# The bias tables of the near heads in places of their own, loaded from tile 37 on

## The diff under test

The table of the first four near heads (bias_b0) gets the third part of the early region, which the indexer has left at tile 32; that of the last four (bias_b1) keeps the first place of the ring, and both are issued and masked earlier: load 4 at step 36.5 in place of 58 and its mask at 45 in place of 63, load 5 at 51 in place of 62.5 and its mask at 57.5 in place of 69.5. Neither load waits for scores any more. The weight ring has both single places only from tile 70 on; before, it had the one from tile 32 and the other until tile 62 and again from 70.

```diff
--- before.py
+++ after.py
@@ -137,8 +137,8 @@
 HALO = ROWS - OWN
 
 
-INDEX_END, XQ_BEGIN, A_KEYS_END, C_END, C_SOFT_END, NAT_END, SOFT_END = 32, 37, 50, 62, 64, 54, 70
-SPARE_END, MIX_END, A_END = 62, 74, 86
+XQ_BEGIN, A_KEYS_END, C_END, C_SOFT_END, NAT_END, SOFT_END = 37, 50, 62, 64, 54, 70
+MIX_END, A_END = 74, 86
 
 
 def group_of(f):
@@ -195,7 +195,7 @@
         put(26.5 + 0.3 * r, ("topk", r))
     put(33, ("hide",))
     for n, load, parts in ((0, B_HALF_END, (38.5, 39)), (1, B_HALF_END, (40, 41)), (2, 44.5, (49.5, 50.25)), (3, 48.75, (54, 55.25)),
-                           (4, 58, (63,)), (5, SPARE_END + 0.5, (69.5,))):
+                           (4, B_HALF_END + 0.5, (45,)), (5, 51, (57.5,))):
         put(load, ("bias_load", n))
         for part, at in enumerate(parts):
             put(at, ("bias_mask", n, part))
@@ -226,7 +226,7 @@
     put(OUT_AT + 5, ("ascale",))
 
     put(MIX_END, ("resid",))
-    put(SPARE_END + 2, ("pad_last",))
+    put(C_SOFT_END, ("pad_last",))
     for c in range(COLS):
         at = OUT_AT + OUT_COLS_AT + OUT_COL_TILES * (c + 1)
         turn = at + 3.25 if c < COLS - 1 else at + 2
@@ -418,7 +418,7 @@
 
     halves = both_halves(2, 3, 0)
     bias = [tensor(f"bias{n}", [2, SEQ], F32, a) for n, a in enumerate(halves)]
-    bias_b = [tensor(f"bias_b{n}", [4, B_KEYS], F32, a) for n, a in enumerate((halves[0], raw_at))]
+    bias_b = [tensor(f"bias_b{n}", [4, B_KEYS], F32, a) for n, a in enumerate((early_at + 2 * TILE, raw_at))]
     soft = [tensor(f"soft{n}", [SOFT_RING // 2, SEQ], F32, a + QUARTER // 2) for n, a in enumerate(halves)]
     soft_b = tensor("soft_b", [SOFT_RING, B_KEYS], F32, halves[0] + QUARTER // 2)
 
@@ -442,7 +442,7 @@
     wide_places += [(KEYS_END + 1, a, TILES) for a in both_halves(2, 3, 1)]
     wide_places += [(end, a, min(gated_from.get(b, TILES) for b in (a, a + TILE))) for end, a in ((A_KEYS_END, keys_at), (A_END, keys_at + 2 * TILE))]
     wide_places += [(C_SOFT_END, halves[1], TILES), (SOFT_END, halves[0], TILES)]
-    single_places = [(INDEX_END, early_at + 2 * TILE, TILES), (NAT_END, early_at + TILE, TILES), (C_END, keys_at + 4 * TILE, TILES),
+    single_places = [(SOFT_END, early_at + 2 * TILE, TILES), (NAT_END, early_at + TILE, TILES), (C_END, keys_at + 4 * TILE, TILES),
                      (MIX_END, keys_at + 5 * TILE, TILES), (SOFT_END, SPARE, TILES), (UP_AT, hi_at, TILES)]
 
 
@@ -539,7 +539,7 @@
             free.append((address, i + 1))
     left = {a: done for a, done in free[WIDE_FROM:] if a in ring_slots}
     wide_places += [(max(left[a], left[a + TILE]), a, TILES) for a in ring_slots[1:-1:2]]
-    single_places += [(left[SPARE], SPARE, SPARE_END), (left[ring_slots[-1]], ring_slots[-1], TILES)]
+    single_places += [(left[ring_slots[-1]], ring_slots[-1], TILES)]
     for i in range(WIDE_FROM, TILES, 2):
         double = min(p for p in wide_places if i + 2 <= p[2])
         singles = sorted(p for p in single_places if i + 2 <= p[2])[:2]
@@ -669,7 +669,7 @@
 
     bias_tables = [(bias[n][0:ROWS], 2 * n, 2, 0, FAR, kmask_ac, 0) for n in range(2)]
     bias_tables += [(bias[n][0:ROWS], 12 + 2 * n, 2, 0, FAR, selection, 4 * (n + 1)) for n in range(2)]
-    bias_tables += [(bias_b[n][0:ROWS], 4 + 4 * n, 4, B_SLOT, B_NEAR, kmask_ac, 10 * (n == 0)) for n in range(2)]
+    bias_tables += [(bias_b[n][0:ROWS], 4 + 4 * n, 4, B_SLOT, B_NEAR, kmask_ac, 0) for n in range(2)]
 
     B_FIRST = soft_no[8]
 
@@ -825,7 +825,7 @@
                     pool.wait_ge(logits_ready, logits_done)
                 else:
 
-                    pool.wait_ge(pair_done, SPARE_END if step[1] == 5 else B_HALF_END)
+                    pool.wait_ge(pair_done, left[SPARE] if step[1] == 5 else B_HALF_END)
                 src = bass.AP(tensor=bias_dram.tensor, offset=f0 * BIAS_SPAN + near, ap=[[1, ROWS], [BIAS_SPAN, heads], [1, SEQ - near]])
                 pool.dma_start(dst[:, :, near - s0:], src).then_inc(bias_loaded[step[1]], 16)
             elif kind == "hide":
```

## The program it belongs to

```python
def reference(x, rel_bias, ..., w_in, ..., w_out, norm2_g, w_up, conv_w, conv_b, w_down):
    # x (1, 512, 2048); w_in (2048, 4424); w_out (2048, 2048); w_up (2048, 11264); w_down (5632, 2048)
    bias_b = rel_bias[:, A_HEADS:A_HEADS + B_HEADS]        # the 8 near heads
    h = rms_norm(x, norm1_g[l])
    proj = h @ w_in[l]
    ...
    oa = diff_attention(aq, ak, av, bias_a, lam, lam_init, a_subln[l])        # 4 heads, all chunks up to the own one
    ob = sliding_window_attention(bq, bk, bv, bias_b, b_sinks[l])             # 8 heads, own chunk and the one before
    oc = dsa_attention(cq, ck, cv, ciq, cik, ciw, bias_c)                     # 4 heads, the 128 keys of highest score
    x = x + jnp.concatenate([oa, ob, oc], axis=-1) @ w_out[l]
    h = rms_norm(x, norm2_g[l])
    g, u = jnp.split(h @ w_up[l], 2, axis=-1)
    return x + (jax.nn.gelu(causal_dwconv(g, ...)) * u) @ w_down[l]

def sliding_window_attention(q, k, v, bias_tab, sinks):
    ...
    s = jnp.einsum('bcqhgd,bckhd->bchgqk', qc, kb) * scale + bias             # bias: one row of 128 keys per query and head
    s = jnp.where(valid, s, -jnp.inf)
    p = softmax over the keys and one sink per head, the sink's share dropped
```

## Where the time went without the edit

| | before |
|---|---|
| median of 3 runs | 674.89 us (674.26 to 675.11) |
| profiled execution | 676.57 us |
| its span, slowest core | 674.8 us |
| cores | 665.4 to 674.8 us |
| TensorE busy | 625.2 us, 93% |
| DMA | 202.70 MB, mean 300 GB/s |

### Its profile

How to read it: one execution, slowest core, us unless ns; L and a number is a source line. 1 busy time by engine, 2 the same in 40 slices (tenths; PEclk the granted TensorE clock), 3 DMA queues, 4 the chain that set the end, 5 groups by cost and what they waited for, 6 DMA issues and landing times.

```text
span 674.8 us, 7161 instructions; the slowest of 8 cores (665.4 to 674.8 us)
## 1 busy us (share of the span) xinstructions
PE 625.2 (93%) x2810; PEld 288.0 (43%) x2810; DVE 189.8 (28%) x413; ACT 167.7 (25%) x340; POOL 54.7 (8%) x87
## 2 busy tenths in 40 slices
PE   5999999999897999999999999999999999866776
PEld 3777678762236893223333333333333333211111
DVE  3674879736457420023100110111011101000000
ACT  5777632523244640011210111011101100000000
POOL 2000000271613020000000000000000000000000
PEclk9999999999997999999999999999999999989799
DMA  7999945689999399999999999999999999999992
GB/s 200 303 299 332 320 166 186 218 270 302 320 320 303 127 285 317 336 334 333 313 347 331 326 337 333 336 336 331 331 334 337 324 345 334 336 326 335 334 337 85
DMA packets 40908, 202.70 MB, mean 300 GB/s; under 512 B 4848, under 2 KB 11776, under 8 KB 22122
## 3 DMA queue, kind: packets, MB, share of 16 engines
q1 hardware_dynamic: 40170, 200.66, 89.8%
q0 software_dynamic: 704, 1.58, 1.1%
HBM read 201.65 MB, written 0.57 MB: 300 GB/s over the span
## 4 chain that ended last, share of the span: by engine, by line
PE 72%; DMA 17%; DVE 5%; ACT 3%; issue 1%; SPq 1%; POOL 1%; ACTq 0%; POOLq 0%; DVEq 0%
PE bank L1548 23%; PE bank L1413 15%; DMA w_two<-in_w_down 13%; PE bank L1420 6%; PE bank L1398 6%; PE bank L1399 5%; PE bank L1400 5%; PE bank L1429 3%; PE bank L1454 2%; PE bank L1719 2%; DMA x_raw<-in_xT 2%; DMA bias_b<-bias_dram 2%; PE bank L1571 1%; DVE w_lo L1137 1%; DVE natq L1179 1%
## 5 line engine op out<-in xcount | busy, mean ns | idle before, releaser
L1548 PE MATMUL bank<-w_two,x2T 128*66 128x512 f32 x320 | 140.0, 594 | 0.0
L1413 PE MATMUL bank<-w_two,gated 128*64 128x512 f32 x296 | 72.9, 624 | 21.9 <-DMA w_two<-in_w_down 21.9
L1548 PEld LDWEIGHTS bank<-w_two,x2T 128*66 128x66 f32 x320 | 43.3, 138 | 94.7 <-issue 94.6
L1369 DVE SCALAR_TENSOR_TENSOR conv<-bank,conv_par,conv 128x64 f32<-128x64 f32 x88 | 18.9, 277 | 217.2 <-ACT conv L1084 216.8
L1398 PE MATMUL bank<-w_hi,acts_hi 128*128 128x512 f32 (+2 forms) x192 | 73.0, 380 | 1.7 <-DVE w_lo L1137 1.6
L1399 PE MATMUL bank<-w_lo,acts_hi 128*128 128x512 f32 (+2 forms) x192 | 71.4, 372 | 0.0
L1400 PE MATMUL bank<-w_hi,acts_lo 128*128 128x512 f32 (+2 forms) x192 | 71.0, 370 | 0.0
L1413 PE MATMUL bank<-w_two,x2T 128*64 128x512 f32 x288 | 68.1, 602 | 0.0
L1413 PEld LDWEIGHTS bank<-w_two,gated 128*64 128x64 f32 x296 | 19.6, 140 | 72.2 <-DMA w_two<-in_w_down 38.4
L1137 DVE TENSOR_TENSOR w_lo<-w_raw,w_hi 128x1024 fp32r<-128x1024 f32 (+1 forms) x40 | 45.2, 1144 | 10.3 <-ACT w_hi L884 10.1
L884 ACT ACTIVATE w_hi<-w_raw 128x1024 fp32r<-128x1024 f32 (+1 forms) x40 | 38.4, 990 | 25.6 <-PE bank L1400 24.7
(11 more groups left out here) (230 smaller groups left out, 637.6 us busy)
## 6 DMA issues: line engine op xcount, KB each, us to landing
w_two<-in_w_up SPq DMA_DIRECT2D x76, 1024.0 KB, 26.2
w_two<-in_w_down SPq DMA_DIRECT2D x37, 1024.0 KB, 31.3
w_raw<-in_w_in SPq DMA_DIRECT2D x32, 512.0 KB, 17.5
w_two<-in_w_out SPq DMA_DIRECT2D x15, 1024.0 KB, 18.2
w_raw<-in_w_up SPq DMA_DIRECT2D x24, 512.0 KB, 25.3
w_two<-in_w_q SPq DMA_DIRECT2D x11, 1024.0 KB, 6.7
w_two<-in_x_and_v SPq DMA_DIRECT2D x7, 1024.0 KB, 13.4
w_raw<-in_w_down SPq DMA_DIRECT2D x13, 512.0 KB, 31.9
```

The source lines that it names most:

```text
L1369: ins = v.scalar_tensor_tensor(conv[:, j, :], window, cp[:, tap:tap + 1], conv[:, j, :], ALU.mult, ALU.add)
L1413: ins = nc.tensor.matmul(bank[b][OWN * k:OWN * (k + 1), :], lhs(k), tile_of(i)[:, k, :], start=first, stop=last)
L1548: ins = nc.tensor.matmul(bank[b][0:ROWS, :], x2T[:, 2 * j + part, :], tile_of(i)[:, part, :], start=j == 0 and part == 0, stop=j == PAIRS ...
```

## On the chip

New time over old: 1.0026, so close to no change.

The changed kernel takes 676.11 us (median of 20 runs) against 674.16 us for the kernel before (20 runs beside them): ratio 1.0026, 95% interval 1.0016 to 1.0037. It is slower by about 1.8 us by this ratio, and by 1.95 us by the medians. The forecast was 673.0 us.

What follows compares the result with a forecast made beforehand. The prediction took weight transfers to set the end, with time won before tile 80 ending them earlier. 1.0 us from the table's chain plus a share of the clock's 3.4 us made about 1.9 us: 673.0 us, range 669.0 to 676.5.

Steps and rivals of the forecast that it cites:

- The transfers set the end; what is won before tile 80 comes off the end: Weight transfers set the kernel's end, so time TensorE wins before tile 80 makes the transfers end earlier by as much.
- The pair is back while the transfers still have idle time, so it counts nothing: Tiles 40 to 70: the ring lacks one pair (1 MB, about 3 us of transfers), back during idle time; counted as nothing.
- The table's chain comes forward by 1.0 us: Around tile 64: without the mask before L1253, TensorE's 4.9 us wait for soft_b shrinks to about 3.9 us.
- A shorter wait may avoid the fall of the clock (3.4 us): After the soft_b wait: a shorter wait may avoid the clock's fall, worth 3.4 us; four chances in ten.
- The rival named in one sentence: Pair back too late before gapless transfers: 3 us less 1 us won, about 677 us; slower by over 0.2% had 0.16.

## Afterwards

### Why the prediction was wrong

The kernel became slower, from 674.16 to 676.11 us by medians (ratio 1.0026, which is 1.8 us), where 673.0 us was forecast, a gain of 1.9 us. The main cause is the pair of tiles that the weight ring lacks until tile 70. With the ring's loss alone, and the bias tables as they were, the kernel took 672.85 us beside 670.14 us for the kernel before (ratio 1.0045, interval 1.0028 to 1.0062). With the early table and the ring as before it took 669.79 us (ratio 0.9996, interval 0.9982 to 1.0009; it used one table for all near heads and left out the load and mask of the second).

- **"The transfers set the end; what is won before tile 80 comes off the end."** For bytes lost this frame held: the bytes that were missing at 232 us were in part still missing at 560 us (below), and the time went up. For time won no run shows it: with the early table and the full ring TensorE won a few tenths there, and the kernel's time didn't move by anything that could be told from nothing.
- **"The pair is back while the transfers still have idle time, so it counts nothing."** This is the step that failed. The idle time that was pointed to, a DMA share of 0.58 at 230 to 234 us on core 7, lies before TensorE has done tile 70 there: SyncE's last w_out load, which waits for that tile, ends its issue at 234.8 us (200.58 + 34.25). It can't be used by a place that comes back at that tile. There was idle time after it too, but it made up only part of the loss. From 232 to 248 us the mean DMA share of the eight cores was 0.71 in the kernel before, so 0.29 x 16 = 4.6 us were idle, and 0.86 in the changed kernel, where 0.14 x 16 = 2.2 us stayed idle. Of the 4 GB/s x 232 us = 0.9 MB that the changed kernel was behind at 232 us, 0.4 MB was made up there. Four test kernels, all run on one chip, show the same by the means of their eight cores. The two whose loads waited longer at the end of this stage had moved 60.7 MB by 232 us, 82.3 MB by 300 us and 170.0 MB by 560 us, and the two others 61.7, 82.8 and 170.7 MB. So 0.5 to 0.7 MB had still not been made up, which at the 335 GB/s of the later slices is 1.5 to 2.1 us.
- **When the pair was missed.** Four loads near the end of the stage (the pairs at tiles 100, 104, 106 and 108) waited for one pair of tiles more because one free single place had no partner. Between the loads that wait for tile 64 and those that wait for tile 66 lies a gap of 16.6 to 18.2 us (core 3) in which SyncE issues no weight load. With one pair less issued before this gap the transfers ran dry sooner. By 219 us, at its end, the kernels with these late waits had moved 58.8 MB and those without 59.6 to 59.7 MB (means of eight cores), while at 210 us the kernel with this late loss alone had still been ahead of the kernel before (57.8 against 56.9 MB). With the late loss alone the kernel took 671.66 us beside 670.14 us (ratio 1.0021, interval 1.0008 to 1.0034). With loads held back only up to the pair at tile 88, and again from that at 128 on, it took 670.72 us (ratio 1.0006, interval 0.9990 to 1.0021), although it moved only 119 GB/s at 80 to 100 us where the kernel before moved 182 (means of eight cores).
- **"The table's chain comes forward by 1.0 us."** For core 7 this was right: TensorE's wait went from 4.9 to 4.0 us, since behind the mask stood natq, ScalarE's copy of a bank that VectorE's next operations need. But it was the number of two cores. Before, the six others waited 3.4 to 3.7 us there, five of them with another 0.8 to 0.9 us for probs_lo, the second part of an exact split that VectorE makes (and the sixth with 0.7 us for w_lo, another), and after the change all eight waited 4.0 us and nothing else: 4.3 to 4.4 us became 4.0. On these five cores the mask seems to have cost time in another way than the forecast had it. It ended before VectorE came to the scores (L1253), but it ran beside VectorE's two operations for probs_lo, which then took 2.98 us in place of 1.33; that went together on every core, but no run tests it by itself. Core 3 of the kernel before, then core 7 of the changed kernel:

```profile
200.17 2.98 DVE L1282 TENSOR_TENSOR probs_lo<-mixed_a,probs_hi 128x528 fp32r<-128x528 f32 x2 [1.81 <-ACT probs_hi L884]
200.77 1.82 POOL L856 TENSOR_TENSOR bias_b<-bias_b,kmask_ac 66x768 f32<-66x768 f32 x1
...
200.88 1.33 DVE L1282 TENSOR_TENSOR probs_lo<-mixed_a,probs_hi 128x528 fp32r<-128x528 f32 x2 [1.81 <-ACT probs_hi L884]
```

From 196 to 232 us TensorE was busy for 30.4 us before and 30.9 us after (means of eight cores), so the early table won 0.5 us where the forecast had 1.0. A term read on the slowest core was taken for that of all.
- **"A shorter wait may avoid the fall of the clock (3.4 us)."** It did not: with TensorE idle for 4.0 us the granted clock still fell on all eight cores towards 0.50 (the level of 1.2 GHz; 1.00 is 2.4 GHz). By the forecast's own sum, on core 7 it fell to 0.73 and 0.85 at 208 to 216 us, (0.27 + 0.15) x 4 = 1.7 us, and on core 3 of the same run to 0.93, 0.50 and 0.71 at 208 to 220 us, (0.07 + 0.50 + 0.29) x 4 = 3.4 us. So the same wait came with a small fall on six cores and one of twice the size on two; before, too, it was six and two, the two being those with a wait of 4.8 to 4.9 us. And the sum was too high for what a fall costs in time. From the end of this wait to the last multiplication of the values of the first heads (L1454) the cores with the small fall took 45.0 us, and those with the large one 46.0 us before and 45.7 to 45.8 us after: 0.7 to 1.0 us more, where the sum says 1.7. (The forecast took 0.9 us for this term; four chances in ten of 3.4 us would have been 1.4.) The Trainium skill (TensorE: Matmul & The Clock Gate, Part 1) says that the monitor of TensorE's activity runs freely and doesn't restart with the kernel, so that the moment of a change varies; the two sizes on cores with the same wait agree with it.
- **The rival named in one sentence** (the pair comes back too late, 3 us less 1 us won, about 677 us) had the mechanism and nearly the size. That it came so near is partly luck, as both of its terms were too large: the pair cost 1.5 to 2.7 us in place of 3, and the early table won 0.5 us of TensorE's time in place of 1. It was given too small a chance, because idle time was read without asking which tile's end would let a load use it.

What stays open: the changed kernel (ratio 1.0026) looks better than the ring's loss alone (1.0045), but the intervals overlap, the second is of 6 runs only, and the two comparisons are apart (the kernel before took 674.16 us in one and 670.14 us in the other). So how much the early tables gave back, between nothing and some 2 us, is not settled. Nor is it settled whether the early part of the loss costs a few tenths (1.0006, interval up to 1.0021), why the whole loss took 1.2 us more than its late part, and what the earlier load and mask of the second table do by themselves.

### What to carry to other kernels

In a kernel that ends on transfers without a gap, a buffer's worth is told by the last moments at which the transfers stand still before that stretch, and by which release ends them: a place missing through that standstill can cost its bytes (here 0.5 to 0.7 MB of 1 MB were not made up), while one missing long before and back in time costs nothing that could be measured here. Write down for each load the tile that it waits for, before and after a change; a place that is used only in a pair with another was worth nothing alone here. And read a small wait on all cores before it enters a sum: here the slowest core's 4.9 us was 3.6 us and a second wait of 0.8 us on most others.

### What the runs showed of the hardware

Loads were held where they are issued. In the kernel in which four loads near tile 64 wait for one pair of tiles more, SyncE issued its last w_out loads on core 3 at 217.86, 226.49 and 232.70 us, the first after a wait of 18.2 us for TensorE, and the transfers stood at a share of 0.02 at 212 to 216 us while TensorE was busy for the whole 4 us. The Trainium skill (DMA: Bandwidth & Descriptors, Anatomy of one DMA — SWDGE (gpsimd) path) says that DMA engines don't wait on semaphores, as the wait happens on the issuing sequencer before dispatch; the trace agrees, with nothing moving (8 GB/s) while the next issue waits for its tile.

An operation of GpSimd beside it went with a slower VectorE: VectorE's two operations for probs_lo took 2.91 to 2.98 us on the five cores on which GpSimd masked the table beside them, and 1.33 us on the three other cores, where the mask began only at their end or after it, and on all eight cores of the changed kernel.

Not expected: one and the same wait of 4.0 us was followed by a fall of the granted clock of 1.7 us on six cores and of 3.4 us on two (the clock missing from 1.00, summed over time), and the larger fall made the stretch to tile 80 only 0.7 to 0.8 us longer.
